# Order of work on three engines around the small embedding projection of a two-block decoder kernel

**Trace summary.** One profiled execution on the slowest core, in us unless ns is written; L12 is line 12 of the kernel. 1 busy time (PEld: TensorE's weight loads), 2 busy tenths in 40 slices (PEclk: granted clock), 3 DMA queues, 4 the chain that ended last, 5 costly groups with the idle time before them and its releaser, 6 DMA issues.

```text
span 2734.9 us, 57760 instructions
## 1 busy us (share of the span) xinstructions
PE 2649.5 (97%) x22814; PEld 2634.5 (96%) x22814; DVE 1812.8 (66%) x2326; ACT 1305.1 (48%) x1514; POOL 313.8 (11%) x325
## 2 busy tenths in 40 slices
PE   7999999997999999999989988999999999999998
PEld 7999999997999999999989988999999999999998
DVE  5555555747888888864466888867577677765444
ACT  4334455344555555444455344554455555554443
POOL 1000000032000000011100867700100000000000
PEclk9999999998999999999999999999999999999999
DMA  6666555563565566566655444455656666666664
GB/s 223 192 192 181 154 162 179 169 214 109 192 195 199 190 198 194 181 208 196 180 170 182 148 146 139 138 180 185 207 184 187 198 192 192 187 200 196 194 193 139
DMA packets 137657, 496.65 MB, mean 182 GB/s; under 512 B 15280, under 2 KB 15280, under 8 KB 137392
## 3 DMA queue, kind: packets, MB, share of 16 engines
q1 hardware_dynamic: 136800, 492.24, 58.2%
q10 hardware_dynamic: 720, 2.49, 0.2%
HBM read 492.57 MB, written 2.10 MB: 181 GB/s over the span
## 4 chain that ended last, share of the span: by engine, by line
PE 85%; DVE 9%; DVEq 3%; ACT 2%; issue 1%; DMA 1%; SPq 0%; ACTq 0%
PE bank L396 83%; DVE w_lo L855 3%; ACT w_hi L607 1%; DVE act_lo L886 1%; PE ps_n L396 1%; DVEq L1167 1%; PE ps_o L396 0%; DVEq L1126 0%; DVE hT L909 0%; DVE proj L1218 0%; PE ps_a L396 0%; DVEq L1137 0%; DVEq L1158 0%; DVE pr L1168 0%; DVEq L1170 0%
## 5 line engine op out<-in xcount | busy, mean ns | idle before, releaser
L855 DVE TENSOR_TENSOR w_lo<-w_raw,w_hi 128x1024 fp32r<-128x1024 f32 x928 | 1130.8, 1231 | 758.9 <-ACT w_hi L607 757.1
L607 ACT ACTIVATE w_hi<-w_raw 128x1024 fp32r<-128x1024 f32 x928 | 976.0, 1055 | 1098.9 <-PE bank L396 985.3
L396 PE MATMUL bank<-act_hi,w_hi 128*128 128x256 f32 x5600 | 1334.7, 280 | 40.4 <-DVE act_lo L886 33.7
L396 PE MATMUL bank<-act_lo,w_hi 128*128 128x256 f32 x5600 | 1322.7, 278 | 0.0
L396 PEld LDWEIGHTS bank<-act_hi,w_hi 128*128 128x128 f32 x5600 | 1060.8, 189 | 42.8 <-DVE act_lo L886 23.7
L396 PEld LDWEIGHTS bank<-act_lo,w_hi 128*128 128x128 f32 x5600 | 1060.8, 189 | 0.8
L396 PE MATMUL bank<-act_hi,w_lo 128*128 128x256 f32 x5600 | 754.5, 277 | 7.5 <-DVE w_lo L855 7.5
L396 PEld LDWEIGHTS bank<-act_hi,w_lo 128*128 128x128 f32 x5600 | 692.5, 189 | 8.1 <-DVE w_lo L855 8.1
L396 PE MATMUL bank<-f_hi,w_hi 128*128 128x256 f32 x1408 | 327.9, 276 | 0.0
L396 PE MATMUL bank<-f_lo,w_hi 128*128 128x256 f32 x1408 | 327.8, 276 | 0.0
L396 PEld LDWEIGHTS bank<-f_hi,w_hi 128*128 128x128 f32 x1408 | 264.4, 188 | 0.0
(11 more groups left out here) (204 smaller groups left out, 1662.9 us busy)
## 6 DMA issues: line engine op xcount, KB each, us to landing
w_raw<-in_w_up SPq DMA_DIRECT2D x352, 512.0 KB, 4.2
w_raw<-in_w_in SPq DMA_DIRECT2D x252, 512.0 KB, 4.1
w_raw<-in_w_down SPq DMA_DIRECT2D x176, 512.0 KB, 4.2
w_raw<-in_w_out SPq DMA_DIRECT2D x64, 512.0 KB, 4.7
w_raw<-in_w_ple_gate SPq DMA_DIRECT2D x32, 512.0 KB, 4.8
w_raw<-in_w_branch_attn SPq DMA_DIRECT2D x16, 512.0 KB, 3.6
w_raw<-in_w_branch_a SPq DMA_DIRECT2D x8, 512.0 KB, 4.1
w_raw<-in_w_branch_b SPq DMA_DIRECT2D x8, 512.0 KB, 3.5
```

Source lines behind the costliest of these rows:

```text
L396: return pe.matmul(o, l, r, start=start, stop=stop, skip_group_check=True)
L607: act.activation(w_hi[:, k, 0:n, :], w_raw[:, k, 0:n, :], ACT.Copy).then_inc(hi_ready, 1)
L855: dve.tensor_tensor(w_lo[:, k, 0:n, :], w_raw[:, k, 0:n, :], w_hi[:, k, 0:n, :].bitcast(F32), ALU.subtract).then_inc(lo_ready, 1)
```

**Timings so far.**

| what | value |
|---|---|
| time, median of 3 | 2735.43 us (2735.33 to 2736.7) |
| profiled execution, its own time | 2736.64 us |
| its span | 2734.9 us |
| granted clock of TensorE, mean | 0.99 |
| TensorE busy | 2649.5 us (97%) |
| VectorE busy | 1812.8 us (66%) |
| ScalarE busy | 1305.1 us (48%) |
| TensorE on the chain that ended last | 85% |
| VectorE on it | 9% |
| last projection piece's `w_lo` products start | 1385.53 us |
| first gate product starts | 1391.19 us |
| `w_lo` products of three later gate pieces start | 1412.80, 1415.52, 1418.24 us |

**Computes.**

```python
f = (jax.nn.gelu(gate_ff, approximate=True) * value) @ w_down[i]
h = h + rmsnorm(f, g_ffn_post[i])
e = p[i] @ w_ple_in[i]                       # 256 -> 2048, the small projection
h = h + jax.nn.sigmoid((h @ w_ple_gate[i]).astype(jnp.float32)).astype(h.dtype) * e
```

**Patch.** TensorE sums the squares behind projection piece 0, not piece 1. The projection's two bodies are both written out (none is a loop), so calls can stand beside any of its eight pieces. ScalarE converts pieces 0 to 2 before the carried copy of the last feed-forward group, copies groups 0 to 4 behind pieces 3 to 7, and copies groups 5, 6 and 7 in between the conversions of gate pieces 0, 1 and 2, behind the rounding of residual quarter 0. VectorE makes quarter 0 behind piece 6 and the other quarters between gate pieces. The first two gate groups alternate piece by piece (`ACROSS`), and of the first group TensorE takes hi by hi, then `w_lo`, then `act_lo`. Here `bank_of` gives the same two banks as before, since no stage sets `spare`.

```diff
+ACROSS = tuple((s, j) for j in range(4) for s in range(2))
...
-        self.crossed = False
+        self.crossed, self.spare, self.late, self.hi_first = (), None, {}, None
+        self.written_out = 1
...
-        if first and self.crossed:
-            return list(CROSSED)
-        return [(s, j) for s, n in enumerate(self.pieces) for j in range(n)]
+        crossed = self.crossed if first else ()
+        return list(crossed) + [(s, j) for s, n in enumerate(self.pieces) for j in range(n) if (s, j) not in crossed]
...
-            st.crossed = True
+            st.crossed = CROSSED
+        st_ple.written_out, st_ple.late = 2, {g + 3: [(g // 4, g % 4)] for g in range(5)}
+        st_gate.crossed, st_gate.hi_first = ACROSS, 16
...
-            body(0, True)
-            if st.bodies > 1:
-                with eng.Fori(1, st.bodies) as i:
+            for i in range(st.written_out):
+                body(i, i == 0)
+            if st.bodies > st.written_out:
+                with eng.Fori(st.written_out, st.bodies) as i:
                     body(i, False)
...
-                    if first and carried and at == min(carry_at, st.pieces[0] - 1):
+                    if not (first and at < ahead):
+                        piece(i, at, s)
+                    if isinstance(i, int) and beside:
+                        beside(i * st.ppb + at)
+                    if first and carried and at == (min(3, st.pieces[0] - 1) if carry_at is None else carry_at):
                         carried()
-                    if j == min(3, st.pieces[s] - 1) and epilogue and not (first and s == 0):
+                    if isinstance(i, int) and st.late:
+                        for e in st.late.get(i * st.ppb + at, ()) if epilogue else ():
+                            epilogue(*e)
+                    elif j == min(3, st.pieces[s] - 1) and epilogue and not (first and s == 0):
                         epilogue(i if s else i - 1, (s - 1) % n)
...
+                        if first and s == 0 and st.hi_first is not None:
+                            pe.wait_ge(hi_ready, q + 1)
+                            for t in range(n):
+                                if t % 2 == 0:
+                                    pe.wait_ge(x_hi_ready, st.hi_first + 2 * j + t // 2 + 1)
+                                for c in range(2):
+                                    mm(ps[:, c * TOK:(c + 1) * TOK], w_hi[:, k, t, c * P:(c + 1) * P],
+                                       xh[:, x0 + j * PIECE_KT + t, :], j == 0 and t == 0 and c == 0, False)
+                            pe.wait_ge(lo_ready, q + 1)
+                            for t in range(n):
+                                for c in range(2):
+                                    mm(ps[:, c * TOK:(c + 1) * TOK], w_lo[:, k, t, c * P:(c + 1) * P],
+                                       xh[:, x0 + j * PIECE_KT + t, :], False, False)
+                            pe.wait_ge(*st.x_ready(j))
+                            for t in range(n):
+                                for c in range(2):
+                                    last = mm(ps[:, c * TOK:(c + 1) * TOK], w_hi[:, k, t, c * P:(c + 1) * P],
+                                              xl[:, x0 + j * PIECE_KT + t, :], False, j == st.pieces[s] - 1 and t == n - 1)
+                            last.then_inc(piece_used, 1)
+                            if beside:
+                                beside(at)
+                            continue
...
-            stream(st_ple, lambda piece: sum_squares(3) if piece == 1 else None)
+            stream(st_ple, lambda piece: sum_squares(3) if piece == 0 else None)
...
+            def ahead(st, pieces):
+                for at in pieces:
+                    hi(st)(0, at, st.walk(True)[at][0])
...
-                    act.wait_ge(piece_used, st.piece0)
+                    act.wait_ge(piece_used, (st_down if n == 3 else st).piece0)
...
-            last = stream(st_ple, copy_to(st_ple, eT), lambda piece: root(3) if piece == 3 else None, last)
-            last()
+            ple_copy = copy_to(st_ple, eT)
+            stream(st_ple, ple_copy, lambda piece: root(3) if piece == 4 else None, last, 2)
+            round_up(3, 0)
+            for n in range(3):
+                ahead(st_gate, (n,))
+                ple_copy(1, n + 1)
+            round_up(3, 1)
+            ahead(st_gate, (3,))
...
-            last_ple = stream(st_gate, ple, lambda piece: round_up(3, piece) if piece < 4 else None)
+            last_ple = stream(st_gate, ple, lambda piece: round_up(3, piece - 2) if piece in (4, 5) else None, ahead=4)
...
-            stream(st_ple, None, lambda piece: root(3) if piece == 3 else None)
             def fed(c):
                 normed(m2T, 1, c)
-            fed(0)
-            fed(1)
+            def beside_ple(piece):
+                if piece == 4:
+                    root(3)
+                if piece == 6:
+                    fed(0)
+            stream(st_ple, None, beside_ple)
             round_off(3, 0)
-            last_ple = stream(st_gate, ple, round_off_beside(3, fed))
+            def beside_gate(piece):
+                if piece == 0:
+                    fed(1)
+                if piece == 1:
+                    round_off(3, 1)
+                if piece == 2:
+                    fed(2)
+                if piece == 3:
+                    round_off(3, 2)
+                    fed(3)
+                if piece == 5:
+                    round_off(3, 3)
+            last_ple = stream(st_gate, ple, beside_gate)
```

More of the change, by code:

```diff
@@ L103, in walk @@
     def walk(self, first):
-        if first and self.crossed:
-            return list(CROSSED)
-        return [(s, j) for s, n in enumerate(self.pieces) for j in range(n)]
+        crossed = self.crossed if first else ()
+        return list(crossed) + [(s, j) for s, n in enumerate(self.pieces) for j in range(n) if (s, j) not in crossed]
     def through(self, i, s):
-        if self.crossed and isinstance(i, int) and i == 0:
-            return max(n for n, (at, _) in enumerate(CROSSED) if at == s) + 1
+        if isinstance(i, int) and i == 0:
+            return max(n for n, (at, _) in enumerate(self.walk(True)) if at == s) + 1
         return i * self.ppb + sum(self.pieces[:s + 1])
@@ L119, in place @@
     done = {"act": 0, "dve": 0}
-    owner = []
+    owner, before, last = [], [], {}
     for st in stages:
@@ L123, in place @@
         n = st.bodies * len(st.slots)
-        for _ in range(n):
+        for g in range(n):
             done[st.evac] += 1
             owner.append((st.evac, done[st.evac]))
+            at = ("spare", id(st.spare), g) if st.spare and g < 2 else ("bank", (group + g) % 2)
+            before.append(last.get(at))
+            last[at] = group + g
         piece += st.bodies * st.ppb
@@ L129, in place @@
     for st in stages:
-        st.owner = owner
+        st.owner, st.before = owner, before
     return piece, group
@@ L317, in build, with bank_of, with_epilogue @@
         for st in (st_up, st_gate, st_up2):
-            st.crossed = True
+            st.crossed = CROSSED
+        st_ple.written_out, st_ple.late = 2, {g + 3: [(g // 4, g % 4)] for g in range(5)}
+        st_gate.crossed, st_gate.hi_first = ACROSS, 16
         place(stages)
         def bodies(eng, st, body):
-            body(0, True)
-            if st.bodies > 1:
-                with eng.Fori(1, st.bodies) as i:
+            for i in range(st.written_out):
+                body(i, i == 0)
+            if st.bodies > st.written_out:
+                with eng.Fori(st.written_out, st.bodies) as i:
                     body(i, False)
-        def with_epilogue(eng, st, piece, epilogue, beside=None, carried=None, carry_at=3):
+        def bank_of(st, i, s):
+            if st.spare and isinstance(i, int) and i == 0 and s < 2:
+                return st.spare[s]
+            return bank[(st.group0 + s) % 2]
+        def with_epilogue(eng, st, piece, epilogue, beside=None, carried=None, carry_at=None, ahead=0):
             n = len(st.slots)
@@ L336, in body @@
                 for at, (s, j) in enumerate(st.walk(first)):
-                    piece(i, at, s)
-                    if first and beside:
-                        beside(at)
-                    if first and carried and at == min(carry_at, st.pieces[0] - 1):
+                    if not (first and at < ahead):
[3 more added lines that the diff above has]
+                    if first and carried and at == (min(3, st.pieces[0] - 1) if carry_at is None else carry_at):
                         carried()
-                    if j == min(3, st.pieces[s] - 1) and epilogue and not (first and s == 0):
+                    if isinstance(i, int) and st.late:
+                        for e in st.late.get(i * st.ppb + at, ()) if epilogue else ():
+                            epilogue(*e)
+                    elif j == min(3, st.pieces[s] - 1) and epilogue and not (first and s == 0):
```

(62 more changed lines are left out.)

**Outcome.** The edit hardly moved the run time (-0.22%).

The changed kernel takes 2730.9 us (median of 17 runs, 2727.84 to 2733.22), the kernel before beside it 2737.03 us (17 runs, 2735.08 to 2740.85). The ratio is 0.9978, with a 95% interval of 0.9972 to 0.9984: 6.1 us, or 0.22%, faster. The profiled execution took 2729.71 us, its span is 2727.9 us against 2734.9 us.

What follows compares the result with a forecast made beforehand. The prediction took TensorE (97% busy) to bound the kernel. The first eight gate pieces would end at 1409.8 instead of 1416.4 us, 6.6 us sooner and kept by later work, giving 2728.9 us, range 2727.0 to 2731.6.

Steps and rivals of the forecast that it cites:

- the hole of 5.1 us ahead of the gate projection: After the embedding projection TensorE waits 5.1 us for the residual's first rounding remainder; the change acts on this hole.
- until the fourth gate remainder at 1400.42: Before the change, VectorE works without a pause to this point; from its end TensorE runs at 2.72 us a piece.
- 1416.4 us for the first eight pieces: Gate projection before the change: time given for TensorE's first eight pieces, against 1409.8 forecast after it.
- some 1.4 us are lost over the projection in copies: Embedding projection before the change: copies that hold up the two banks cost some 1.4 us.
- VectorE sets the end: VectorE sets the hole's end; after the change it finishes the fifth remainder near 1399.8, where TensorE waits about 1.7 us.
- the gate stage would start at 1386.3 us: TensorE starts at about 1386.3 instead of 1391.2, with 1.4 us lost to the late copy of group 5.
- The change puts TensorE's sum behind piece 0, so the root and quarter 0 come about 3 us sooner: In the projection, the earlier sum of squares brings the root and residual quarter 0 forward by about 3 us.
- Quarter 0 rounded at about 1383.4: Residual quarter 0 is rounded at about 1383.4; VectorE then has eight 1.14 us passes and three 2.4 us quarters.
- If the clock still falls, VectorE's wait hides it: Gate stage: a fall of TensorE's clock is hidden by its wait for VectorE, put at about 1.7 us.
- The size: First eight gate pieces done at 1409.8 where before it was 1416.4: 6.6 us sooner.
- all later work keeps the gain: Behind the first eight gate pieces all work is TensorE's, so the 6.6 us is kept.

**Why the prediction was right, and where it was not.**

The forecast was faster, 2728.9 us with a range of 2727.0 to 2731.6 us; measured were 2730.9 us and 6.1 us less than before. The forecast saving was 6.6 us, taken from a median of 2735.43 us over three runs; the kernel before, timed beside the changed one, took 2737.03 us, and this accounts for most of the 2.0 us between 2728.9 and 2730.9.

The steps are judged on an interval of the profiled executions: from the start of the last remainder products of the down projection to the start of those of the ninth gate piece. It took 46.90 us before and takes 41.12 us now, a local gain of 5.78 us.

The main cause is that VectorE's queue of residual quarters, roundings and weight remainders both starts 5.0 us sooner and delivers the gate weights' remainders in the order in which TensorE asks for them. Neither alone gives the gain. With only ScalarE's order in the projection put back (one conversion ahead, no late copies) the kernel took 2737.8 us, ratio 1.0006 to the kernel before, and 4.84 of the 5.78 us of the local gain were gone. With only VectorE's order from quarter 1 on put back it took 2735.67 us, and 4.11 us were gone. The parts overlap, so the two losses don't add up.

- That the hole of 5.1 us ahead of the gate projection can be won: right, as far as the start goes. TensorE's first gate product comes 4.50 us sooner from the start of the interval, and the clock is 1.00 over the gate stage's first 16 us, where it was 0.85 over the first 11.5 us. But the 1.4 us without work in those 11.5 us were TensorE's wait for the third gate remainder and not the clock's, and since it still had to wait there, the rows show nothing lost by the slow clock before the change.
- That VectorE worked without a pause "until the fourth gate remainder at 1400.42": a misreading, it is the third. The sum's 1416.4 us for the first eight pieces fits the third (its products start at 1401.69 us, five more pieces at 2.72 us follow), so the forecast was not spoilt by it.
- That some 1.4 us are lost over the projection in copies: 1.1 us by the trace, as its products took 14.19 us from the start of the interval to those of the last piece where the changed kernel's undisturbed pace gives 13.1 us, and 0.42 us of this was a wait for a conversion.
- That VectorE sets the end, with the fifth gate remainder as the last thing TensorE waits for: right. TensorE waited 1.69 us for it (1.7 forecast). It resumed 29.21 us after the start of the interval, 0.75 us later than the forecast 1399.8 us is (28.46 us); the wait came out right because TensorE reached it late too.
- That the gate stage would start at 1386.3 us (14.96 us after the start of the interval), behind a wait of 1.4 us for the copy of group 5: it was 15.35 us, 0.4 us late, behind 1.50 us.
- "The change puts TensorE's sum behind piece 0, so the root and quarter 0 come about 3 us sooner": this step failed, in size and in cause. The root's reciprocal came 2.0 us sooner and quarter 0 5.0 us sooner. With the sum alone put back behind piece 1, quarter 0 moved by 0.5 us and the interval by 0.64 us; with quarter 0 alone moved from behind piece 6 to behind piece 7 it moved by 1.4 us; with ScalarE's order in the projection put back it moved by 3.0 us. Together that is 4.9 of the 5.0 us, so most of it is ScalarE's order. Without that order both the conversion of piece 6 (3.0 us) and the reciprocal (4.0 us) were later, and by the rows either alone would have held quarter 0 back. Its rounding was 4.9 us later, as it also stood behind the last copy.
- "Quarter 0 rounded at about 1383.4": within 0.3 us. Before the change it was rounded at 1388.67 us, so this is 5.3 us sooner and more than the 3 us explain; the number was better than the reason given for it.
- "If the clock still falls, VectorE's wait hides it": true in one run and not in another. With ScalarE's order put back the clock fell to 0.51 and TensorE still waited 1.55 us for the fifth remainder. With quarter 0 alone moved behind the projection the wait for the copy was 2.86 us, the clock was 0.57 to 0.58 for four microseconds, all slack before the fifth remainder was used up and 1.34 us were lost. In the changed kernel it did not fall.
- The size: 5.78 us in the interval and not 6.6. Quarter 0 was rounded 0.3 us later than summed, and from there to the end of the fifth remainder VectorE took 16.8 us and not 16.3. Twice its remainder of a quarter had to wait 0.1 us for ScalarE's rounding (it ended at 1389.43 us, VectorE's instruction started at 1389.46), and the quarters took 2.44 us each and not 2.4; behind the fifth remainder TensorE took another 0.1 us more than the sum.
- That all later work keeps the gain: nothing contradicts it. From the ninth gate piece's remainder products to the end there are 1316.7 us before and 1315.7 us after, but the same stretch took 1315.7 to 1319.0 us over the changed kernel and its variants, so one pair does not show it closely. The timed saving of 6.1 us (4.4 to 7.7 us) beside the local 5.78 us does.
- Not seen ahead: the order of products (hi, remainder, `act_lo`) asks for the fifth remainder 0.9 us sooner than the ordinary order. With the ordinary order the interval was 0.81 us shorter, and the median was the same 2730.9 us.

The Trainium skill, "Perfetto Trace Analysis", section "Optimization Strategy", advises to find the gaps of the engine that should be saturated, to see which semaphore ends each and to make that dependency start sooner. Here the engine that ended the hole was not the one to change alone: the runs show that most of VectorE's earlier start (3.0 of 5.0 us) hung on ScalarE's order.

**What to carry to other kernels.**

Where two engines feed a third, fill the feeder's idle time in the stage before: here ScalarE's order gave 3.0 of the 5.0 us by which VectorE begins the next stage's work sooner. Then put that feeder's queue in the order of the consumer's requests; a remainder behind work that nobody waits for yet cost waits of 0.78 and 2.55 us and, behind the longer one, the clock. When copies are delayed to make room, watch the wait for their bank: grown from 1.5 to 2.9 us it brought the clock down too, and took 1.7 us of slack beside the 1.3 us that were lost. And a slow clock costs something only where no later wait takes it up: look for the next wait before pricing it.

**What the runs showed of the hardware.**

TensorE's granted clock fell to about 0.5 to 0.6, near its lower level of 1.2 GHz, behind waits of 5.05, 2.86, 2.62 and 2.55 us, and stayed up behind waits of 1.50, 1.69 and 1.87 us. In one run (VectorE's whole order put back) it also fell behind a wait of only 1.79 us: windows of two microseconds show 0.64 and then 0.51. In that run the clock had already been down (0.58, 0.57) from 1386 to 1390 us, and was at 1.00 from 1390 to 1396 us. So the length of a single wait does not settle it. Each of these is from one profiled execution of its kernel; whether the clock falls at the same place in every execution is not shown. The Trainium skill, "TensorE: Matmul & The Clock Gate", section "HAM oscillation — how this bites in real kernels", describes matmul bursts that restart at the lower clock after waiting for data; the falls above agree with that. The fall behind 1.79 us is what I had not expected: the changed kernel's own two waits, of 1.50 and 1.69 us, are not far from it.
